# A gated DeltaNet recurrence: the chunk inverse applied to the state's products, with chunks laid out by head halves

## The chip, the core and the metric

One NeuronCore of a Trainium2 chip runs the whole block in one launch. The metric is the device time of that launch in microseconds; the profile shows one execution of it, engine by engine: PE multiplies matrices, DVE and ACT work on rows of up to 128 partitions, POOL makes masks, SP and ACT issue transfers.

## The reference

One layer of a hybrid encoder on 1024 tokens of 1024 numbers. A combined projection feeds two branches, and the branches' outputs are gated, merged, projected back and normed. The change is in the first branch, a gated delta rule of 8 heads (64 wide) in 16 chunks of 64 tokens:

```
m_low = strict_lower(kb @ k.T * decay)          # kb = beta * k, per head and chunk
t_inv = inverse(m_low + I)
w_val = t_inv @ vb;  k_cum = t_inv @ (kb * exp(g))
a_qk  = (q @ k.T) * decay;  q_g = q * exp(g);  k_tail = k * exp(g_last - g)

def step(state, xs):                             # 16 times, one chunk after the other
    u = w_c - k_cum_c @ state
    o = q_g_c @ state + a_c @ u
    state = state * g_last_c + k_tail_c.T @ u
```

The second branch is causal attention with forget gates; it comes later in the program.

## The kernel before, in words

Heads stand in pairs: pair `p` (0 to 3) holds head `p` on partitions 0 to 63 and head `4 + p` on 64 to 127; the half is called `b`. A tile `t` (0 to 7) is 128 tokens, two chunks `c`. Each engine has its program written out by hand, in the order in which it stands; semaphores order the engines against each other. `x` is the chunk's number, `2 * t + c`.

The stages that the change touches, in the order of time:

- **Projections.** `project` (L134) multiplies one 128-row step of a weight tile with 512 tokens, as three matrix products of 128x128 by 512 (L143 to L145). A weight tile is 16 such steps.
- **`kk`** (L1019), after weight tiles 6 and 7: products of keys with keys for the chunk matrices, through `chunk_products` (L1009).
- **The tile stage**, one tile behind each of weight tiles 17 to 24: PE multiplies keys by queries (`chunk_products`, L1014) and transposes keys and values of the tile (L1059, L1062, 128x128); DVE multiplies the scores by the decay (`tile_scores`); ACT copies the transposed keys and values out under three scales (`tile_operands`, L625). Meanwhile DVE inverts all 128 chunk matrices row by row (`substitute`); the result goes to memory and comes back a tile at a time (`load_tt`, L400).
- **The recurrence**, with the last 6.5 weight tiles' steps as filler: `fill(n)` (L1067) issues n projection steps between the small products, so that PE has work while DVE and ACT answer. `keys_through(t)` applies the inverse to the keys of a tile, ACT copies the result back (`take_kct`); `values_through(t)` applies it to the values, in PSUM; `from_state(t, c)` adds the keys' product with the state to that and multiplies queries by the state; DVE copies u out (L903, in `chunk`, L895); `from_values(t, c)` makes the update of the state (L1134) and the second part of the output (L1140); DVE adds it to the decayed state (L900, L907). `o_sums` sums squares of a finished tile's outputs, and ACT norms it (`o_norms`). ACT also evicts the projections (`take_spill`, L614) and makes the output gates (`z_exp`, `z_sigmoid`) of rows that SP loads into `zg` (L412) when the inverse has left that buffer.

All of this stage's small products have 64 rows and 64 columns, in fp32. An operand on partitions 0 to 63 or 64 to 127 and an output on partitions 0 to 63 or 64 to 127 give four places in the PE array, called quarters here; (0,1) is the one that reads the lower half and writes the upper. The loops choose the quarters: in `keys_through` four products in a row go to four quarters, in `values_through` to two in turn, (0,0) and (1,1):

```
for p in range(PAIRS):            # keys_through, L1083
    for b in range(2):
        for c in range(2):        # reads half c, writes half b
            matmul(pa[half_rows(b), c, ...], kt[half_rows(c), p, ...], tinv[half_rows(c), ...])
for p in range(PAIRS):            # values_through, L1093
    for b in range(2):
        for c in range(2):        # reads half c, writes half c
            matmul(pb[half_rows(c), b, ...], tinv[half_rows(c), ...], vt[half_rows(c), p, ...])
```

## Time and profile before

| | us |
|---|---|
| three runs | 986.4, 987.33, 990.15 |
| their median | 987.33 |
| the profiled execution | 986.48 |
| its span, first to last instruction | 984.7 |
| first filler step of the recurrence | 348.43 |
| first instruction of the next block on PE | 482.77 |

Times in the rows are microseconds from the span's start. A fp32 product of this kernel's small kind stands in the trace as two MATMUL records; here they are called passes, so a group of 16 products has x32. The profile merges neighbouring records of a line into one row, with the number at its end; the time behind the start reaches from the first record's start to the last one's end, and the end of a matmul is modelled.

### The profile page before, as it was taken

The numbers are of one execution on the slowest core, as the hardware profiler recorded it, in microseconds if no ns is written. First come the engines' busy times: TensorE is split into PE (matmuls) and PEld (weight loads), VectorE is DVE, ScalarE is ACT, GpSimd is POOL, SyncE is SP. The second block draws the span as 40 slices with busy tenths as digits, with TensorE's granted clock in tenths as the row PEclk, the third lists the DMA queues.
The fourth block names the chain that finished last, engine by engine and source line by source line (L and its number), as shares of the span: only waits on it lengthen the run. The fifth ranks groups of instructions, "written<-read, shape, count | busy, mean of one in ns | idle before, by whom it ended". The sixth has DMA issues, their size and how long they took to land.

```text
span 984.7 us, 15641 instructions
## 1 busy us (share of the span) xinstructions
PE 947.5 (96%) x6288; PEld 724.9 (74%) x6288; DVE 602.7 (61%) x949; ACT 463.8 (47%) x850; POOL 19.7 (2%) x28
## 2 busy tenths in 40 slices
PE   4999999999999999999989989999899999999997
PEld 3778787788888877777766566666666888888886
DVE  7387569799999723333378577776765334237252
ACT  7465654533555335432546637456454624244131
POOL 1000002020000000000000000000000000000000
PEclk9999999999999999999999999999999999999999
DMA  8111351259322661212263333306112531233062
GB/s 253 31 47 43 96 168 46 66 183 205 95 78 90 207 205 55 77 56 87 86 184 99 107 118 119 115 37 199 47 55 79 168 107 53 86 107 107 15 202 84
DMA packets 115039, 104.85 MB, mean 106 GB/s; under 512 B 33488, under 2 KB 95056, under 8 KB 114584
## 3 DMA queue, kind: packets, MB, share of 16 engines
q1 hardware_dynamic: 103304, 80.26, 28.0%
q10 hardware_dynamic: 10512, 19.40, 5.3%
q0 software_dynamic: 1152, 4.19, 1.3%
q8 instruction: 50, 0.82, 0.3%
q14 instruction: 21, 0.17, 0.0%
HBM read 76.84 MB, written 27.00 MB: 105 GB/s over the span
## 4 chain that ended last, share of the span: by engine, by line
PE 42%; DVE 5%; issue 2%; ACT 2%; DVEq 0%; ACTq 0%
PE pj L2107 5%; PE pj L2109 5%; PE pj L2108 5%; PE pc L2238 3%; PE pa L2206 2%; PE pa L2175 1%; PE pj L2118 1%; PE pj L2120 1%; PE pj L2119 1%; DVE pa L1888 1%; PE pb L2264 1%; PE pb L2253 1%; PE pc L2372 1%; PE pb L2372 1%; PE pa L2372 1%
## 5 line engine op out<-in xcount | busy, mean ns | idle before, releaser
L143 PE MATMUL pj<-h_hi,w_hi 128*128 128x512 f32 x504 | 202.5, 402 | 1.7 <-ACT xc L620 1.1
L145 PE MATMUL pj<-h_hi,w_lo 128*128 128x512 f32 x504 | 196.6, 390 | 0.0
L144 PE MATMUL pj<-h_lo,w_hi 128*128 128x512 f32 x504 | 196.5, 390 | 0.0
L143 PEld LDWEIGHTS pj<-h_hi,w_hi 128*128 128x128 f32 x504 | 94.5, 188 | 24.3 <-issue 2.6
L145 PEld LDWEIGHTS pj<-h_hi,w_lo 128*128 128x128 f32 x504 | 94.6, 188 | 20.1
L144 PEld LDWEIGHTS pj<-h_lo,w_hi 128*128 128x128 f32 x504 | 94.7, 188 | 18.3 <-issue 0.2
L2107 PE MATMUL pj<-h_hi,w_hi 128*128 128x512 f32 x248 | 101.9, 411 | 0.3 <-PEq L297 0.3
L2109 PE MATMUL pj<-h_hi,w_lo 128*128 128x512 f32 x248 | 96.9, 391 | 0.0
L2108 PE MATMUL pj<-h_lo,w_hi 128*128 128x512 f32 x248 | 96.7, 390 | 0.0
L620 ACT ACTIVATE xc<-pj 128x512 f32<-128x512 f32 x40 | 23.8, 596 | 92.6 <-PE pj L145 92.1
L2107 PEld LDWEIGHTS pj<-h_hi,w_hi 128*128 128x128 f32 x248 | 46.5, 188 | 18.8 <-issue 9.4
L823 DVE TENSOR_TENSOR zg<-zg,tmp 128x62 f32<-128x62 f32 (+30 forms) x62 | 55.1, 889 | 2.1
L820 DVE TENSOR_TENSOR tmp<-zg 128x62 f32<-128x62 f32 (+30 forms) x62 | 55.1, 889 | 1.7
L131 DVE TENSOR_TENSOR w_lo<-w_raw,w_hi 128x1024 fp32r<-128x1024 f32 x33 | 40.2, 1219 | 23.7 <-ACT w_hi L127 23.7
L2108 PEld LDWEIGHTS pj<-h_lo,w_hi 128*128 128x128 f32 x248 | 46.6, 188 | 10.4 <-issue 1.4
L2109 PEld LDWEIGHTS pj<-h_hi,w_lo 128*128 128x128 f32 x248 | 46.5, 188 | 10.2
L1913 DVE TENSOR_TENSOR fa<-fa 128x512 f32<-128x512 f32 (+3 forms) x80 | 39.0, 528 | 20.8 <-PE pc L2238 13.5
L1621 ACT ACTIVATE fa<-pa,ccol 128x512 f32<-128x512 f32 (+3 forms) x48 | 27.6, 575 | 44.7 <-PE pc L2238 29.1
L794 DVE SCALAR_TENSOR_TENSOR qkv<-xc,cst,qkv 128x1024 f32<-128x1024 f32 x36 | 46.2, 1284 | 1.1
L127 ACT ACTIVATE w_hi<-w_raw 128x1024 fp32r<-128x1024 f32 x33 | 34.9, 1056 | 9.0 <-ACT xc L620 9.0
L1589 ACT ACTIVATE gates<-pj,ngb 128x512 f32<-128x512 f32 x16 | 11.0, 687 | 59.1 <-PE pj L2109 58.9
L2238 PE MATMUL pc<-fa,rv 128*64 128x512 f32 (+3 forms) x192 | 37.8, 501 | 0.0
(345 smaller groups left out, 1883.9 us busy)
## 6 DMA issues: line engine op xcount, KB each, us to landing
w_raw<-in_w_in SPq DMA_DIRECT2D x48, 512.0 KB, 4.2
fox_scratch<-xc ACTq DMA_DIRECT2D x40, 256.0 KB, 2.2
qkv<-in_x SPq DMA_DIRECT2D x8, 512.0 KB, 6.5
fa<-rows_scratch POOLq DMA_DIRECT2D x8, 512.0 KB, 4.8
rv<-fr_scratch SPq DMA_DIRECT2D x16, 256.0 KB, 4.1
ma<-m_scratch SPq DMA_DIRECT2D x8, 512.0 KB, 4.3
rv<-in_w_out SPq DMA_DIRECT2D x8, 512.0 KB, 3.7
w_raw<-in_x SPq DMA_DIRECT2D x8, 512.0 KB, 4.4
```

What stands on the lines that cost most here:

```text
L131: nc.vector.tensor_tensor(w_lo[:, slot], w_raw[:, slot], w_hi[:, slot].bitcast(F32), ALU.subtract).then_inc(w_ready, 1)
L143: nc.tensor.matmul(o, w_hi[:, slot, k], h_hi[:, k, cols], start=(k == 0), stop=False)
L144: nc.tensor.matmul(o, w_hi[:, slot, k], h_lo[:, k, cols], start=False, stop=False)
L145: last = nc.tensor.matmul(o, w_lo[:, slot, k], h_hi[:, k, cols], start=False, stop=(k == KT - 1))
L794: nc.vector.scalar_tensor_tensor(y, src, tap, y, ALU.mult, ALU.add).then_inc(conv_step, 1)
L820: nc.vector.tensor_tensor(part, tm[:, j:j + 1, j + 1:C].broadcast_to([P, j, w]), tm[:, 0:j, j:j + 1].broadcast_to([P, j, w]), ALU.mult).th ...
L823: nc.vector.tensor_tensor(tm[:, 0:j, j + 1:C], tm[:, 0:j, j + 1:C], part, ALU.add).then_inc(m_step, 1)
L1913: nc.vector.tensor_tensor(total[h][hh][:, cols], total[h][hh][:, cols], weight[v % 2][hh][:, cols], ALU.add).then_inc(acc_done, 1)
L2107: nc.tensor.matmul(o, w_hi[:, n % 2, k], h_hi[:, k, cols], start=(k == 0), stop=False)
L2108: nc.tensor.matmul(o, w_hi[:, n % 2, k], h_lo[:, k, cols], start=False, stop=False)
L2109: last = nc.tensor.matmul(o, w_lo[:, n % 2, k], h_hi[:, k, cols], start=False, stop=(k == KT - 1))
L2238: last = nc.tensor.matmul(pv_bank[head_rows(hh), cols], v_tok[:, j, head_rows(hh)], src[:, cols], start=(j == 0), stop=(j == 4 * h + 3), s ...
```

## The change

The inverse is no longer applied to keys and values ahead of the state. For each chunk PE multiplies the raw keys by the state (with the queries' products in between), DVE scales that by a row factor and subtracts it from the scaled values, PE applies the inverse to the difference (`through`, 8 products), and DVE copies u out. `keys_through`, `values_through` and ACT's `take_kct` go, and so do the 64 copies of ACT that scaled the keys; `chunk`, `from_state`, `from_values` and `fill`'s places change. A chunk's data lie by head halves: both heads of a pair at one chunk take the 128 partitions, where one head's two chunks did; pairs 2 and 3 have their halves swapped in some buffers (`side`). Groups go over the four quarters. The transposes of 128x128 become products of 64x64 with the identity, and three kinds of transfers are issued as more and smaller ones: a tile of the inverse as 4 instead of 1 (`load_tt`), `zg` as 8 instead of 4, and the up-projection's weights, in the next block, as 2 per tile.

```diff
                 def load_tt(t):
-                    sp.dma_start(tinv[:, t % 2], tt_tile[t]).then_inc(tt_loaded[t % 2], 16)
+                    for b in range(2):
+                        for c in range(2):
+                            sp.dma_start(tinv[half_rows(b), t % 2, c], tt_chunk[b, 2 * t + c]).then_inc(tt_loaded[t % 2], 16)
-                    sp.dma_start(zg[:, p], fox_dram[(N_FOX + p) * P:(N_FOX + p + 1) * P, :]).then_inc(z_loaded, 16)
+                    for b in range(2):
+                        row = (N_FOX + p) * P + DH * b
+                        sp.dma_start(zg[half_rows(1 - b), p], fox_dram[row:row + DH, :]).then_inc(z_loaded, 16)
-                    sp.wait_ge(wu_mm, t - 1)
-                    sp.wait_ge(kct_mm, t - 1)
+                    sp.wait_ge(u_mm, 2 * t - 2)
...
-                    for p in range(PAIRS):
-                        for b in range(2):
-                            h = PAIRS * b + p
-                            src = pa[:, 0, P * p + DH * b:P * p + DH * b + DH]
-                            nc.scalar.activation(ktail[:, t, p, b], src, ACT.Copy, scale=tok3[:, 1, t, h:h + 1])
-                            last = nc.scalar.activation(kt[:, p, P * t + DH * b:P * t + DH * b + DH], src, ACT.Copy,
-                                                        scale=tok3[:, 0, t, h:h + 1])
+                    for x in (2 * t, 2 * t + 1):
+                        for p in range(PAIRS):
+                            last = nc.scalar.activation(ktail[:, x, p], pa[:, p // 2, chunk_cols(2 * (x % 2) + p % 2)], ACT.Copy,
+                                                        scale=tok3[:, 1, x, p:p + 1])
...
-                def take_kct(t):
-                    act.wait_ge(kct_mm, t + 1)
-                    nc.scalar.activation(kt[:, :, tok_cols(t)].rearrange("p a (c i) -> p c a i", c=2),
-                                         pa[:, :, 0:PAIRS * C].rearrange("p c (a i) -> p c a i", i=C), ACT.Copy,
-                                         scale=-1.0).then_inc(kct_out, 1)
...
-                    nc.vector.tensor_copy(vt[rows, :, tok_cols(t)].rearrange("p a (b d) -> p b a d", b=2),
-                                          pb[rows, :, 0:PAIRS * DH].rearrange("p b (a d) -> p b a d", d=DH)).then_inc(u_done, 1)
+                    nc.vector.tensor_tensor(from_keys, pb[:, 0, 0:PAIRS * DH].rearrange("p (a d) -> p a d", d=DH),
+                                            tok3[:, 0, x].unsqueeze(2).broadcast_to([P, PAIRS, DH]),
+                                            ALU.mult).then_inc(r_step, 1)
+                    dve.wait_ge(r_step, 2 * x + 1)
+                    nc.vector.tensor_tensor(values, values, from_keys, ALU.subtract).then_inc(r_step, 1)
+                    dve.wait_ge(u_mm, x + 1)
+                    nc.vector.tensor_copy(by_bank(values), pb[:, :, U_COL:U_COL + 2 * DH].rearrange("p g (a d) -> p g a d", d=DH)
+                                          ).then_inc(u_done, 1)
                     dve.wait_ge(su_mm, x + 1)
                     dve.wait_ge(s_decay, x + 1)
-                    nc.vector.tensor_tensor(after, s_dec, pc[:, 0, 0:PAIRS * DH].rearrange("p (a d) -> p a d", d=DH),
+                    nc.vector.tensor_tensor(by_bank(after), by_bank(s_dec),
+                                            pb[:, :, S_COL:S_COL + 2 * DH].rearrange("p g (a d) -> p g a d", d=DH),
...
-                def chunk_products(o, t, col, right):
-                    for c in range(2):
-                        cols = slice(P * t + C * c, P * t + C * c + C)
-                        for p in range(PAIRS):
-                            for b in range(2):
+                def key_products(o, t, col):
+                    for p in range(PAIRS):
+                        for b in range(2):
+                            for c in range(2):
+                                cols = chunk_cols(2 * t + c)
                                 last = nc.tensor.matmul(o[half_rows(c), b, col + C * p:col + C * p + C],
-                                                        kt[half_rows(b), p, cols], right[half_rows(b), p, cols],
+                                                        kt[half_rows(b), p, cols], kt[half_rows(b), p, cols],
...
-                        chunk_products(pb, t, 0, qt).then_inc(kq_mm, 1)
-                        for p in range(PAIRS):
-                            last = nc.tensor.transpose(pa[:, 0, P * p:P * p + P], kt[:, p, tok_cols(t)], ident[:, :])
+                        for x in (2 * t, 2 * t + 1):
+                            for p in (0, 2, 1, 3):
+                                for b in range(2):
+                                    last = nc.tensor.matmul(pb[half_rows(side(b, p)), p // 2, chunk_cols(2 * (x % 2) + p % 2)],
+                                                            kt[half_rows(b), p, chunk_cols(x)], qt[half_rows(b), p, chunk_cols(x)],
+                                                            start=True, stop=True)
+                        last.then_inc(kq_mm, 1)
...
+                            for p in range(PAIRS):
+                                for b in range(2):
+                                    last = nc.tensor.matmul(pc[half_rows(b), 0, chunk_cols(PAIRS * (x % 2) + p)],
+                                                            vt[half_rows(b), p, chunk_cols(x)], ident[half_rows(b), half_rows(b)],
+                                                            start=True, stop=True)
...
-                def keys_through(t):
-                    pe.wait_ge(tt_loaded[t % 2], 16 * (t // 2) + 16)
-                    pe.wait_ge(kv_scaled, 2 * NT)
-                    if t >= 2:
-                        pe.wait_ge(ors_done, 2 * t - 3)
-                    for p in range(PAIRS):
-                        for b in range(2):
-                            for c in range(2):
-                                last = nc.tensor.matmul(pa[half_rows(b), c, C * p:C * p + C],
-                                                        kt[half_rows(c), p, head_cols(t, b)],
-                                                        tinv[half_rows(c), t % 2, PAIRS * b + p], start=True, stop=True)
-                    last.then_inc(kct_mm, 1)
-                def values_through(t):
-                    pe.wait_ge(u_done, 2 * t)
-                    for p in range(PAIRS):
-                        for b in range(2):
-                            for c in range(2):
-                                last = nc.tensor.matmul(pb[half_rows(c), b, C * p:C * p + C],
-                                                        tinv[half_rows(c), t % 2, PAIRS * b + p],
-                                                        vt[half_rows(c), p, head_cols(t, b)], start=(p == 0), stop=False,
-                                                        skip_group_check=True)
-                    last.then_inc(wu_mm, 1)
...
+                        pe.wait_ge(kv_scaled, 2 * NT)
                     if c == 0:
-                        pe.wait_ge(kct_out, t + 1)
-                        pe.wait_ge(wu_mm, t + 1)
-                    for p in range(PAIRS):
-                        for b in range(2):
-                            last = nc.tensor.matmul(pb[half_rows(c), b, C * p:C * p + C], kt[half_rows(b), p, cols],
-                                                    now[half_rows(b), p], start=False, stop=True, skip_group_check=True)
-                    last.then_inc(ks_mm, 1)
...
+                            keys = nc.tensor.matmul(pb[half_rows(b), 0, chunk_cols(p)], kt[half_rows(b), p, cols],
+                                                    now[half_rows(b), p], start=True, stop=True)
+                            queries = nc.tensor.matmul(o_banks(t)[half_rows(1 - b), p // 2, chunk_cols(2 * (p % 2) + c)],
+                                                       now[half_rows(b), p], qt[half_rows(b), p, cols],
+                                                       start=(c == 0 and p % 2 == 0), stop=False, skip_group_check=True)
+                    keys.then_inc(ks_mm, 1)
+                    queries.then_inc(qs_mm, 1)
+
+                def through(t, c):
+                    x = 2 * t + c
+                    pe.wait_ge(tt_loaded[t % 2], 64 * (t // 2) + 64)
+                    pe.wait_ge(r_step, 2 * x + 2)
+                    for p in (0, 2, 1, 3):
+                        for b in range(2):
+                            last = nc.tensor.matmul(pb[half_rows(side(b, p)), p // 2, U_COL + DH * (p % 2):U_COL + DH * (p % 2) + DH],
+                                                    tinv[half_rows(b), t % 2, c, p],
+                                                    vt[half_rows(b), p, chunk_cols(x)], start=True, stop=True)
+                    last.then_inc(u_mm, 1)
...
+                            rows = half_rows(side(b, p))
+                            states = nc.tensor.matmul(pb[half_rows(b), p // 2, S_COL + DH * (p % 2):S_COL + DH * (p % 2) + DH],
+                                                      ktail[rows, x, p], vt[rows, p, cols],
+                                                      start=True, stop=True)
+                            outs = nc.tensor.matmul(o_banks(t)[half_rows(1 - b), p // 2, chunk_cols(2 * (p % 2) + c)], vt[rows, p, cols],
+                                                    at[rows, x, p], start=False, stop=True, skip_group_check=True)
+                    states.then_inc(su_mm, 1)
+                    outs.then_inc(au_mm, 1)
...
-                fill(2)
-                keys_through(0)
-                values_through(0)
+                    nc.tensor.matmul(o_banks(t)[:, 0], blk_ones[:, :], vt[:, :, tok_cols(t)], start=True, stop=True).then_inc(ossq_mm, 1)
+
                 for t in range(NT):
-                    fill(2)
+                    fill(1)
                     from_state(t, 0)
                     fill(2)
                     if t:
                         o_sums(t - 1)
+                    through(t, 0)
+                    fill(1)
                     from_values(t, 0)
                     fill(2)
-                    if t + 1 < NT:
-                        keys_through(t + 1)
-                    fill(1)
                     from_state(t, 1)
                     fill(2)
+                    through(t, 1)
+                    fill(2)
                     from_values(t, 1)
-                    if t + 1 < NT:
-                        values_through(t + 1)
-                    fill(3 if t else 1)
+                    fill(2)
```

The order in which PE issues at the start of the recurrence, before (`pj` is the projections' bank, `tmp` holds the inverse, L145 ends a projection step):

```order
L145 MATMUL pj<-h_hi,w_lo 128x512
L143 MATMUL pj<-h_hi,w_hi 128x512
L144 MATMUL pj<-h_lo,w_hi 128x512
L145 MATMUL pj<-h_hi,w_lo 128x512
L1086 MATMUL pa<-tmp,qkv 64x64 x16
L1096 MATMUL pb<-qkv,tmp 64x64 x16
L143 MATMUL pj<-h_hi,w_hi 128x512
```

and now, where L1123 and L1125 are `from_state`'s products with keys and with queries:

```order
L146 MATMUL pj<-h_hi,w_lo 128x512
L144 MATMUL pj<-h_hi,w_hi 128x512
L145 MATMUL pj<-h_lo,w_hi 128x512
L146 MATMUL pj<-h_hi,w_lo 128x512
L1123 MATMUL pb<-state,qkv 64x64
L1125 MATMUL pc<-qkv,state 64x64
L1123 MATMUL pb<-state,qkv 64x64
```

The products with the state stand one filler step behind the last weight tile of the stage before, where four steps and the two groups with the inverse stood ahead of them.

PE from a chunk's products with the state to its next small group, at tile 1, before (L1149 is `o_sums`, L1134 and L1140 are `from_values`):

```order
L1123 MATMUL pc<-qkv,state 64x64 x8
L143 MATMUL pj<-h_hi,w_hi 128x512
L144 MATMUL pj<-h_lo,w_hi 128x512
L145 MATMUL pj<-h_hi,w_lo 128x512
L143 MATMUL pj<-h_hi,w_hi 128x512
L144 MATMUL pj<-h_lo,w_hi 128x512
L145 MATMUL pj<-h_hi,w_lo 128x512
L1149 MATMUL pa<-qkv,blk_ones 128x512
L1134 MATMUL pc<-qkv,big 64x64 x8
L1140 MATMUL pc<-att,qkv 64x64 x8
```

and now (L1137 is `through`; `from_values` follows the last row):

```order
L1125 MATMUL pa<-qkv,state 64x64
L144 MATMUL pj<-h_hi,w_hi 128x512
L145 MATMUL pj<-h_lo,w_hi 128x512
L146 MATMUL pj<-h_hi,w_lo 128x512
L144 MATMUL pj<-h_hi,w_hi 128x512
L145 MATMUL pj<-h_lo,w_hi 128x512
L146 MATMUL pj<-h_hi,w_lo 128x512
L1160 MATMUL pc<-qkv,blk_ones 128x512
L1137 MATMUL pb<-qkv,tmp 64x64 x8
L144 MATMUL pj<-h_hi,w_hi 128x512
L145 MATMUL pj<-h_lo,w_hi 128x512
L146 MATMUL pj<-h_hi,w_lo 128x512
```

A group of 8 products and one filler step now stand between `o_sums` and `from_values`.

DVE at the start of the recurrence, with what each instruction waits for, before (`ebuf` is the gate's buffer, L912 is `z_plus`):

```order
L131 TENSOR_TENSOR w_lo<-w_raw,w_hi 128x1024 [waits w_hi_done]
L893 MEMSET state 128x256
L900 TENSOR_TENSOR state<-state,gl 128x256 [waits s_done]
L903 COPY qkv<-pb 64x2x4x64 [waits ks_mm]
L907 TENSOR_TENSOR state<-state,pc 128x256 [waits s_decay,su_mm]
L912 TENSOR_SCALAR ebuf<-ebuf 128x1024 [waits zexp_done]
L900 TENSOR_TENSOR state<-state,gl 128x256 [waits s_done]
```

and now:

```order
L132 TENSOR_TENSOR w_lo<-w_raw,w_hi 128x1024 [waits w_hi_done]
L901 MEMSET state 128x256
L908 TENSOR_TENSOR state<-state,gl 128x256 [waits s_done]
L913 TENSOR_TENSOR mq<-pb,tok 128x256 [waits ks_mm,kv_scaled]
L917 TENSOR_TENSOR qkv<-qkv,mq 128x4x64 [waits r_step]
L919 COPY qkv<-pb 128x4x64 [waits u_mm]
L923 TENSOR_TENSOR state<-state,pb 128x256 [waits s_decay,su_mm]
L929 TENSOR_SCALAR ebuf<-ebuf 128x1024 [waits zexp_done]
L908 TENSOR_TENSOR state<-state,gl 128x256 [waits s_done]
```

A chunk has five instructions on DVE, where it had three, and two of them (L913 and L917) stand ahead of a product that PE waits to issue.

## Rows read from the trace of the kernel before

**Rows 1.** The page's first part: busy time, share and instructions of the engines.

```profile
PE 947.5 (96%) x6288; PEld 724.9 (74%) x6288; DVE 602.7 (61%) x949; ACT 463.8 (47%) x850; POOL 19.7 (2%) x28
```

**Rows 2.** Busy time by stretch: PE, PEld, DVE, ACT, POOL; granted clock, DMA share, GB/s.

```profile
348.43:475.96 127.53, 127.31 (x1839) 97.79 (x1838) 46.25 (x74) 48.51 (x68) 0.00 (x0) 1.00 0.29 89
```

**Rows 3.** PE in order of time, tile 2 of the recurrence: start, us, what.

```profile
383.17 0.62 PE L1112 MATMUL pb<-state,qkv 64*64 64x64 f32 x13
...
383.68 0.63 PE L1123 MATMUL pc<-qkv,state 64*64 64x64 f32 x15
384.24 0.50 PE L143 MATMUL pj<-h_hi,w_hi 128*128 128x512 f32 x1
...
385.74 1.02 PE L1149 MATMUL pa<-qkv,blk_ones 128*128 128x512 f32 x2
386.69 0.68 PE L1134 MATMUL pc<-qkv,big 64*64 64x64 f32 x16
...
387.76 0.50 PE L143 MATMUL pj<-h_hi,w_hi 128*128 128x512 f32 x1
...
389.35 0.69 PE L1086 MATMUL pa<-tmp,qkv 64*64 64x64 f32 x32
389.97 0.50 PE L143 MATMUL pj<-h_hi,w_hi 128*128 128x512 f32 x1
...
393.53 0.68 PE L1134 MATMUL pc<-qkv,big 64*64 64x64 f32 x16
...
395.54 0.50 PE L143 MATMUL pj<-h_hi,w_hi 128*128 128x512 f32 x1
...
399.17 0.27 PE L1112 MATMUL pb<-state,qkv 64*64 64x64 f32 x2
```

**Rows 4.** PE in order of time: two calls of kk, and the tile stage's group.

```profile
104.50 1.39 PE L1014 MATMUL pb<-qkv 64*64 64x64 f32 x58
...
107.17 0.50 PE L143 MATMUL pj<-h_hi,w_hi 128*128 128x512 f32 x1
...
234.77 0.98 PE L1014 MATMUL pb<-qkv 64*64 64x64 f32 x32
235.67 0.65 PE L1059 MATMUL pa<-ident,qkv 128*128 128x128 f32 x4
...
236.52 0.48 PE L143 MATMUL pj<-h_hi,w_hi 128*128 128x512 f32 x1
```

**Rows 5.** ACT and DVE at the recurrence's start: start, us, what, idle before and releaser.

```profile
348.63 0.60 ACT L620 ACTIVATE xc<-pj 128x512 f32<-128x512 f32 x1 [4.84 <-PE pj L145]
...
350.78 1.23 DVE L131 TENSOR_TENSOR w_lo<-w_raw,w_hi 128x1024 fp32r<-128x1024 f32 x1 [9.05 <-ACT w_hi L127]
352.01 0.27 DVE L893 MEMSET state<- 128x256 f32 x1
```

**Rows 6.** DVE's groups in the recurrence: busy us, mean ns, idle before and releaser.

```profile
L903 DVE COPY qkv<-pb 64x512 f32<-64x512 f32 x16 | 11.0, 689 | 35.9 <-PE pb L1112 35.9
L907 DVE TENSOR_TENSOR state<-state,pc 128x256 f32<-128x256 f32 x16 | 6.7, 421 | 37.6 <-PE pc L1134 37.6
```

**Rows 7.** DVE and PE in order of time: one wait of PE for DVE.

```profile
503.73 0.68 DVE L1860 TENSOR_TENSOR fa<-pj,fa 128x512 f32<-128x512 f32 x1
...
504.47 0.50 PE L2118 MATMUL pj<-ya_hi,up_hi 128*128 128x512 f32 x1 [1.87 <-DVE fa L1860]
```

**Rows 8.** SP, ACT and DVE in order of time: the inverse and the gate's rows come in.

```profile
345.42 0.99 SPq L401 DMA_DIRECT2D tmp<-tt_scratch  x2
...
347.45 3.77 SPq L412 DMA_DIRECT2D zg<-fox_scratch  x4
...
358.48 1.06 ACT L665 ACTIVATE ebuf<-zg 128x1024 f32<-128x1024 f32 x1 [6.94 <-DMA zg<-fox_scratch]
...
359.57 0.69 DVE L912 TENSOR_SCALAR ebuf<-ebuf 128x1024 f32<-128x1024 f32 x1 [2.44 <-ACT ebuf L665]
```

**Rows 9.** Busy time by stretch, columns as in rows 2: a wait of PE and what follows.

```profile
495.00:505.00 10.00, 7.29 (x32) 5.26 (x32) 5.42 (x11) 6.95 (x16) 0.00 (x0) 1.00 0.75 224
505.00:520.00 15.00, 14.57 (x73) 10.62 (x74) 13.51 (x39) 4.97 (x8) 0.00 (x0) 0.89 0.33 111
```

More of the change, by code:

```diff
@@ L685, in spill @@
                         next_hi(n)
-                take_kct(0)
                 for t in range(NT):
@@ L897, in chunk @@
                     now, after = state[:, x % 2], state[:, (x + 1) % 2]
-                    rows = half_rows(c)
+                    values = vt[:, :, chunk_cols(x)]
                     dve.wait_ge(s_done, x + 1)
```

125 lines of the change are left out of this document (63 added, 62 removed).

## The prediction

> **What bounds the kernel now.** The first view to read is the busy time of the engines: PE is busy 96% of the span, DVE 61%, ACT 47% [rows 1]. A share like that is a mean, so the second view is the recurrence by itself: from its first filler step to the end of `o_sums(7)` PE is busy 127.31 of 127.53 us, at the granted clock of 1.00, which is the level of 2.4 GHz [rows 2]. There is no wait to remove here. The stage's time is PE's own issue time, and only shorter issue, or a new wait, changes it. The third view, PE in order of time, says what that issue time is made of [rows 3]. A tile lasts from 383.17 to 399.17, 16.00 us, with 12 filler steps in it.
>
> Three prices come out of those rows. *A filler step:* five take 3.63 us (395.54 to 399.17), two take 1.59 (387.76 to 389.35), so one more costs 0.68 and a stretch between small groups costs 0.23 on top, once. *Small products on two quarters:* 16 take 1.07 us (383.17 to 384.24, and 386.69 to 387.76), 32 in a row take 2.01 (393.53 to 395.54): 0.94 per 16 and 0.13 at the end. *On four quarters:* the 16 of `keys_through` take 0.62 (389.35 to 389.97), with the same end 0.47 for each further 16. So a product costs 0.059 us on two quarters and 0.029 on four.
>
> **The recurrence.** All groups of 16 in the new order take the four quarters in turn; I price them as `keys_through`. Per tile: two `from_state` save 2 x 0.45, two `from_values` 2 x 0.45, `keys_through` goes with its boundary (0.62 + 0.23), `values_through` goes (0.94). Two `through` of 8 products come: 0.24 + 0.15 = 0.39 each, and each parts a stretch of fillers, 0.23. That is -0.90 - 0.90 - 0.85 - 0.94 + 0.78 + 0.46 = -2.35, so 13.65 us per tile and **-18.8 us** for eight.
>
> Whether issue can be that dense is weighed once: `keys_through` starts 32 passes in less than the 0.62 us after which the next step starts, under 20 ns each [rows 3]. The Trainium skill, "TensorE: Matmul & The Clock Gate", Part 1, has the time from one matmul's start to the next never below about 25 ns, however small it is. By that page a group of 16 would last an estimated 0.95 us and `through` 0.55, and the total would be near 994, no change. The trace disagrees with it, at L1086.
>
> Does DVE keep up? It has two more operations per chunk of 128x256; the nearest row is the state's update at 0.421 us [rows 6], and handing a result to PE takes 0.05 (504.41 to 504.47 [rows 7]). From `from_state`'s start: keys done after about 0.68 (group and the tail of a product), 0.05, multiply 0.42, subtract 0.42, hand-overs 0.08: 1.65 us, where PE reaches `through` after 0.62 + 1.59 = 2.21. Slack 0.56. From `through` to `from_values(t, 0)`: 0.39 of group plus about 0.05 of tail, 0.05, the copy 0.42, 0.05 makes 0.96 against 0.39 + 0.91 = 1.30. Slack 0.34, the smallest of the loop. So DVE's 16 x 0.84 = 13.5 us lie beside PE and are costed at nothing; if the fillers did not cover them, the second rival is the price. The copy itself gets shorter (0.689 [rows 6] for 64 rows of 512, now 128 rows of 256). ACT loses `take_kct`; it is 47% busy and PE waits for it nowhere in this stage.
>
> **`kk`.** Its 64 products take 2.67 us now (104.50 to 107.17 [rows 4]) on two quarters; on four 4 x 0.47 + 0.15 = 2.03. Two calls: **-1.3**.
>
> **The tile stage.** Now 1.75 us per tile (234.77 to 236.52 [rows 4]): scores 0.90, eight transposes 0.85. Then: scores 0.47 and keys 0.47 on four quarters, values 0.94 on two (their output half is their input half), end 0.15: 2.03. **+2.2** for eight. ACT's copies of a tile fall from 24 to 16; PE does not wait for ACT here, so nothing for that.
>
> **The start.** PE now issues one filler step (0.78 with its boundary) and then `from_state(0, 0)`, which needs the cleared state. DVE clears it behind its w_lo split, that behind ACT's w_hi, that behind the first spill at 348.63; the clearing ends at 352.01 + 0.27 = 352.28 [rows 5], 3.85 us after the first filler step at 348.43. Before, two groups and four steps covered that. So PE waits 3.85 - 0.78 = 3.07: **+3.1**. Nothing in the new order moves the clearing.
>
> A second wait may follow. On DVE `from_keys(0, 1)` stands behind `z_plus(0)`, this behind ACT's `z_exp(0)`, which waited 6.94 us for `zg` and began at 358.48 [rows 8]. On SP six more issues for two tiles of the inverse now stand ahead of `zg` (about 0.5 each: two took 0.99), and `zg` is eight issues of half the size, not four in 3.77. PE reaches `through(0, 1)` 3.85 + 7.9 us after the first filler step, near 360.3; z_plus ended at 359.57 + 0.69 = 360.26, two DVE operations make it 361.2. That is a wait of 0.9, up to 3.7 if all six issues delay the landing. Also a pause can cost clock: after 2.71 us of idle PE in ten, the granted clock was 0.89 in the next 15 us, part of it at the lower of the two levels, 1.2 GHz: 15 x 0.11 = 1.65 us lost [rows 9]. A lower clock makes PE later and so eats the wait for `zg`; I do not add both. I take **+1.7** for the two together, between 0 and 3.7.
>
> Other transfers: the inverse of later tiles is issued some 20 us ahead of use, and the up-projection's doubled issues (16 more of about 0.5) stand on SP beside 130 us of PE work. Nothing.
>
> **The sum.** The profiled execution took 986.48: -18.8 - 1.3 + 2.2 + 3.1 + 1.7 = -13.1, so 973.4. The median of the runs shown is 0.85 above it; I forecast **974.2** for the median. Own range 968 to 979: the first-tile waits between 0 and 3.7 beyond the clearing, and 10% on the group's saving.
>
> **The rivals.**
>
> *No cost at the start.* The order may give the clearing earlier than I read it, or the lost issue is made up by later slack. Against it: the release chain [rows 5]. It gives 974.2 - 3.1 - 1.7 = 969.4. Chance 0.12.
>
> *The loop becomes the chain's.* If DVE's two operations take 0.7 rather than 0.42 (the copy's mean is 0.689 [rows 6]), the chain to `through` is 2.2 us against 2.21, and that to `from_values` is 1.24 against 1.30; other DVE work in between (gates, norms, splits of weights at 1.23 [rows 5]) then pushes it over. At half a microsecond for each of 16 chunks it gives +8, 982. Against it: 46 of 127 us busy on DVE [rows 2]. Chance 0.13.
>
> *The four quarters do not help (slower).* `keys_through` sends its two row halves to different banks; in the new groups (0,0) and (1,1) write one bank. If that lets only two quarters run at a time, at 1.07 us for 16, a tile loses again 4 x 0.45 in its groups of 16 and 2 x 0.24 in `through`: 2.28 x 8 = 18.2. The tile stage's scores and keys lose 0.94 x 8 = 7.5. `kk` keeps its banks by row half and loses nothing. Together +25.7: about 1000, slower than before. It decides from about 0.044 us a product: 13.1 us over 896 products (512 and 128 in the recurrence, 256 in the tile stage) is 0.015 above 0.029. For it: no row has this mix of banks on four quarters. Against it: L1123 writes one bank from both row halves, and 15 of its passes take 0.63 us, where L1134 with one row half takes 0.68 for 16 [rows 3]; sharing costs nothing there. Chance 0.06; with a part of it, and no change, 0.03. The Trainium skill, "TensorEngine Tiling (Array Packing)", Gotcha 1, says that different row tiles cannot access the same PSUM bank at the same time. By that rule this rival would be the forecast; the trace disagrees at L1123.
>
> **How the numbers follow.** My forecast has 0.66, the start without cost 0.12, the chain 0.13, the quarters 0.09. About half a per cent, 4.9 us, is what a measurement of this kernel can tell from no change, so faster means below 982.4. Forecast and first rival lie below it, the chain's case at the edge with a bit over half of it below: 0.66 + 0.12 + 0.08 = 0.86; the same 0.05 + 0.03 = 0.08; slower 0.06. The range takes in the first two cases and most of the chain's: 967 to 982.
>
> **What would show it.** Right: a tile of the recurrence at 13.6 to 13.7 us, groups of `from_state` and `from_values` at 0.62, `through` at 0.39; `kk` at 2.03 and the tile stage at 2.03; one wait of PE of about 3 us ahead of the first `from_state`, released by DVE's clearing; DVE multiply and subtract near 0.42 and no wait of PE at `through` or `from_values` after the first tile. Wrong: groups near 1 us (quarters), waits of PE for DVE in each chunk (chain), no wait at the start, or a granted clock under 1 over more than the first tile or two.

## The result, and the profile after

| us | before | after |
|---|---|---|
| median of 8 runs | 987.22 | 983.05 |
| ratio, 95% interval | | 0.9945, 0.9926 to 0.9965 |
| the profiled execution | 986.48 | 982.88 |

The changed kernel is faster by 4 to 5 us (4.2 between the medians, 5.4 by the ratio), half a per cent: the forecast's direction and about a third of its size. It lies 4 us above the forecast's own range (968 to 979) and 1 us above the one that takes in the rivals (967 to 982), and it misses the 982.4 below which the forecast would call it faster, though the interval is clear of no change. The two profiled executions differ by 3.6 us where the forecast had 13.1; the ledger says where the other 9.5 us went:

| stretch on PE | forecast | before | after | difference |
|---|---|---|---|---|
| to the first projection step | 0 | 47.31 | 48.38 | +1.07 |
| to the product behind `kk` (with both calls of `kk`) | -1.3 | 119.50 | 118.21 | -1.29 |
| to the first filler step (with the tile stage) | +2.2 | 181.62 | 183.68 | +2.06 |
| recurrence, to the first product of the next block | -14.0 | 134.34 | 127.02 | -7.32 |
| from there to the end | 0 | 501.9 | 503.8 | +1.9 |

The steady state first. The page's first part answers to [rows 1], and PE in order of time, at tiles 2 and 3, to [rows 3] (columns as there):

```profile
PE 938.6 (96%) x6484; PEld 710.2 (72%) x6484; DVE 611.4 (62%) x981; ACT 446.9 (46%) x778; POOL 19.7 (2%) x28
```

```profile
402.67 0.27 PE L1123 MATMUL pb<-state,qkv 64*64 64x64 f32 x1
...
403.30 0.50 PE L144 MATMUL pj<-h_hi,w_hi 128*128 128x512 f32 x1
...
411.48 0.46 PE L1137 MATMUL pb<-qkv,tmp 64*64 64x64 f32 x16
411.87 0.50 PE L144 MATMUL pj<-h_hi,w_hi 128*128 128x512 f32 x1
...
413.48 0.27 PE L1150 MATMUL pb<-qkv,big 64*64 64x64 f32 x1
...
414.10 0.50 PE L144 MATMUL pj<-h_hi,w_hi 128*128 128x512 f32 x1
...
416.39 0.27 PE L1123 MATMUL pb<-state,qkv 64*64 64x64 f32 x1
```

`from_state` takes 0.63 us (402.67 to 403.30), `through` 0.39 (411.48 to 411.87), `from_values` 0.62 (413.48 to 414.10), a tile 13.72 (402.67 to 416.39) where it took 16.00. The same order of time gives the stages before it, which answer to [rows 4]:

```profile
105.55 1.16 PE L1031 MATMUL pb<-qkv 64*64 64x64 f32 x64
...
107.57 0.50 PE L144 MATMUL pj<-h_hi,w_hi 128*128 128x512 f32 x1
...
234.52 0.69 PE L1080 MATMUL pb<-qkv 64*64 64x64 f32 x32
...
236.53 0.50 PE L144 MATMUL pj<-h_hi,w_hi 128*128 128x512 f32 x1
```

`kk` takes 2.02 us, and the tile stage 2.01 (234.52 to 236.53). So far every price of the forecast stands. Of the missing 9.5 us, 6.7 are in the recurrence, and there in its first tile. Busy time by stretch (columns as in [rows 2]: PE, PEld, DVE, ACT, POOL, granted clock, DMA share, GB/s):

```profile
350.27:354.18 3.91, 0.84 (x4) 0.38 (x3) 1.52 (x3) 1.65 (x2) 0.00 (x0) 0.88 0.79 171
354.18:360.24 6.06, 6.06 (x57) 4.11 (x58) 1.68 (x4) 0.00 (x0) 0.00 (x0) 0.51 1.06 277
360.24:364.73 4.49, 4.49 (x77) 3.21 (x76) 0.42 (x1) 0.00 (x0) 0.00 (x0) 1.00 1.06 217
364.73:367.90 3.17, 0.01 (x1) 0.03 (x1) 1.79 (x4) 2.27 (x3) 0.00 (x0) 0.85 0.31 73
367.90:374.00 6.10, 6.10 (x58) 4.60 (x59) 1.83 (x3) 2.62 (x4) 0.00 (x0) 0.52 0.32 90
375.29:470.38 95.09, 95.09 (x1384) 66.24 (x1384) 47.05 (x91) 37.34 (x52) 0.00 (x0) 1.00 0.26 76
```

Read the PE column and the granted clock together: PE stands for 3.07 us, then works 6 us at half speed (a granted clock of 0.51, the 1.2 GHz level), works 4.5 us at full speed, stands for 3.17, and works 6 us at half speed again. From tile 1 on, in 95.09 us, it neither waits nor slows. PE, SP, ACT and DVE in order of time say what it stood for, and answer to [rows 5, 8]:

```profile
344.97 5.22 SPq L422 DMA_DIRECT2D tmp<-tt_scratch  x8
350.23 0.60 SPq L118 DMA_DIRECT2D w_raw<-in_w_in  x1
350.94 5.04 SPq L435 DMA_DIRECT2D zg<-fox_scratch  x8
...
353.85 0.27 DVE L901 MEMSET state<- 128x256 f32 x1
354.18 0.36 PE L1123 MATMUL pb<-state,qkv 64*64 64x64 f32 x1 [3.07 <-DVE state L901]
...
364.84 1.06 ACT L675 ACTIVATE ebuf<-zg 128x1024 f32<-128x1024 f32 x1 [12.25 <-DMA zg<-fox_scratch]
365.93 0.69 DVE L929 TENSOR_SCALAR ebuf<-ebuf 128x1024 f32<-128x1024 f32 x1 [4.51 <-ACT ebuf L675]
366.54 0.42 DVE L908 TENSOR_TENSOR state<-state,gl 128x256 f32<-128x256 f32 x1
366.88 0.42 DVE L913 TENSOR_TENSOR mq<-pb,tok 128x256 f32<-128x256 f32 x1
367.33 0.43 DVE L917 TENSOR_TENSOR qkv<-qkv,mq 128x256 f32<-128x256 f32 x1
367.90 0.70 PE L1137 MATMUL pb<-qkv,tmp 64*64 64x64 f32 x16 [3.17 <-DVE qkv L917]
```

The last six rows are one chain: the gate's rows land, ACT's `z_exp` runs, DVE's `z_plus`, then the second chunk's three operations that stand behind it on DVE, then `through(0, 1)`. From the first issue of the inverse (344.97) to `z_exp` it took 19.9 us; before, 13.1 (345.42 to 358.48).

### The profile page after: what moved, and what is told of

Read it like the earlier page. It is cut to its first block, busy times and chain, and to the rows that moved or that the text cites. A ratio compares the mean times of both kernels' runs of the same rounds, so it can differ in the third digit from the quotient of the medians.

```text
span 981.1 us, 16049 instructions
## 1 busy us (share of the span) xinstructions
PE 938.6 (96%) x6484; PEld 710.2 (72%) x6484; DVE 611.4 (62%) x981; ACT 446.9 (46%) x778; POOL 19.7 (2%) x28
## 4 chain that ended last, share of the span: by engine, by line
PE 42%; DVE 5%; issue 2%; ACT 2%; DVEq 0%; ACTq 0%
PE pj L2116 5%; PE pj L2118 5%; PE pj L2117 5%; PE pc L2247 3%; PE pa L2215 2%; PE pa L2184 1%; PE pj L2127 1%; PE pj L2129 1%; PE pj L2128 1%; DVE pa L1897 1%; PE pb L2273 1%; PE pb L2262 1%; PE pc L2381 1%; PE pb L2381 1%; PE pa L2381 1%
## 5 line engine op out<-in xcount | busy, mean ns | idle before, releaser
L145 PE MATMUL pj<-h_lo,w_hi 128*128 128x512 f32 x504 | 198.3, 393 | 0.0
L145 PEld LDWEIGHTS pj<-h_lo,w_hi 128*128 128x128 f32 x504 | 95.5, 190 | 18.1 <-issue 0.2
L1922 DVE TENSOR_TENSOR fa<-fa 128x512 f32<-128x512 f32 (+3 forms) x80 | 39.1, 528 | 21.4 <-PE pc L2247 13.5
```

The lines of the kernel that those rows point to most:

```text
L145: nc.tensor.matmul(o, w_hi[:, slot, k], h_lo[:, k, cols], start=False, stop=False)
L1922: nc.vector.tensor_tensor(total[h][hh][:, cols], total[h][hh][:, cols], weight[v % 2][hh][:, cols], ALU.add).then_inc(acc_done, 1)
```

## The experiments

Theory A held that the two waits are separate and that the rows' landing sets the second, whatever PE does before it; theory B that the first wait is the cause and the second follows from the clock. Differences between kernels below are mostly of medians from different sets of runs; the kernel before lay between 986.93 and 989.44 in these sets, so such a difference holds to about 2 us.

**The state cleared early.** On DVE the clearing moves ahead of the last w_lo split:

```diff
                 for n in range(N_Z, N_G):
+                    if n == N_G - 1:
+                        nc.vector.memset(state[:, 0], 0.0).then_inc(s_done, 1)
                     if n > N_Z:
                         split_lo(dve, n + 2, n % 2)
...
-                nc.vector.memset(state[:, 0], 0.0).then_inc(s_done, 1)
```

> The changed kernel with one move on DVE: the state is cleared ahead of the last w_lo split, so that the products with the first state do not wait for it. Theory A (two waits in a row, each followed by a stretch at the lower clock, and the second wait ends at the time at which the gate's rows have landed, whatever PE did before): the first wait of 3.07 us and its slow stretch go, PE reaches the second product with the inverse some 6 us earlier and waits there until the same moment, about 9 us instead of 3.2; total within 1 us of the changed kernel, 982 to 983. Theory B (the clearing is the cause, and the second wait only follows from what it does to the clock): the wait at the second product with the inverse stays at 3 us or shrinks, total 977.

Measured: 983.30 us, ratio to before 0.9959 (0.9945 to 0.9974). No change, as theory A said. The waits of PE in the stage (line, what for: us in total, times, longest) show where the 3.07 us went:

```profile
PE pb L1138 <- DVE qkv L918: 8.8, 2, 7.0
```

The wait for the state is gone; 1.8 us stand at `through(0, 0)`, since the first chunk's two operations are still behind that split, and 7.0 at `through(0, 1)`. A wait was moved, not removed.

**The gates one tile later.** ACT's `z_exp` and `z_sigmoid` and DVE's `z_plus` and `z_gate` of pair p go to tile p + 1, each of the four places like this one:

```diff
-                    if t < PAIRS:
-                        z_plus(t)
+                    if 1 <= t <= PAIRS:
+                        z_plus(t - 1)
```

> The changed kernel with the output gates of pair p worked one tile later on ACT and DVE (tiles 1 to 4 instead of 0 to 3), so that no operation of the second chunk stands behind the gate's rows. Theory A: the wait of 3.2 us at the second product with the inverse goes, and with it the slow stretch from 367 to 374, which cost about 3.2; the first wait and its slow stretch stay: 6 us faster, 977. Theory B: the second wait is late values or keys for another reason and stays, no change, 983.

Measured: 975.03 us, 0.9876 (0.9853 to 0.9899): 8 us below the changed kernel by the medians, 7 by the ratios. The waits of PE in the stage:

```profile
PE pb L1123 <- DVE state L901: 3.1, 1, 3.1
PE pb L1137 <- DVE qkv L917: 0.3, 1, 0.3
```

The wait at `through(0, 1)` fell from 3.2 to 0.3 and no slow stretch follows there. Theory B falls. Of the 2 us more than expected, up to 1.7 can be the first slow stretch's, which isn't shown: it lasted 3.4 us in this profile, 6.8 in that of the change, behind the same wait.

**Both.** The two edits together.

> Both moves, the clearing early and the gates one tile later. Theory A: no wait of PE in the first tile, granted clock 1.00 throughout the recurrence, its length from first filler step to the last o_sums 134.3 less 18.8, about 115.5 us; 12 us faster than the changed kernel, about 971. Theory B: about 977.

Measured: 974.28 us, 0.9868 (0.9850 to 0.9885), 3 us more than theory A gave: the 1.8 us at `through(0, 0)` remain, with a slow stretch of 3.4 behind them.

**The rows' issues ahead of the second tile's inverse.**

```diff
                 load_tt(0)
-                load_tt(1)
                 load_tile(29)
...
+                load_tt(1)
                 load_tile(30)
```

> The changed kernel with one move on SP: the four issues for the second tile of the inverse stand behind those for the gate's rows, not ahead. Theory A with the number of issues as the reason that the rows land late: the rows land about 2.6 us earlier, the wait at the second product with the inverse falls from 3.2 to about 0.6, and its slow stretch may go: 2.6 to 5.5 us faster, 977.5 to 980.5. Rival C (the rows land late because the transfers share the memory system with the weight tile, however they are issued): the landing moves by less than 1 us, no change, 983.

Measured: 976.29 us, 0.9890 (0.9873 to 0.9906): 5 to 7 us below the changed kernel, where theory A gave 2.6 to 5.5. From the first issue of the inverse to `z_exp` it took 16.7 us (344.17 to 360.89) where the change has 19.9. PE's wait at `through(0, 1)` fell less than forecast, to 1.8 where 0.6 was expected, but no slow stretch follows it:

```profile
PE pb L1137 <- DVE qkv L917: 1.8, 1, 1.8
```

So the place in the queue costs 3.2 us of lateness. It doesn't say why the rows then still need 13.4 us from their own first issue (11.0 before).

**The rows in two issues.**

```diff
-                for p in range(PAIRS):
-                    for b in range(2):
-                        row = (N_FOX + p) * P + DH * b
-                        sp.dma_start(zg[half_rows(1 - b), p], fox_dram[row:row + DH, :]).then_inc(z_loaded, 16)
+                for b in range(2):
+                    sp.dma_start(zg[half_rows(1 - b)], fox_dram[N_FOX * P:(N_FOX + PAIRS) * P, :].rearrange(
+                        "(p b i) s -> b i p s", p=PAIRS, b=2)[b]).then_inc(z_loaded, 16)
```

> The changed kernel with the gate's rows loaded by two issues on SP (one for each half of the partitions, all four pairs at once), not eight; everything else as in the change, the second tile's inverse ahead of them again. If the number of issues makes the rows late: the issues take about 1.3 us instead of 5.0, the rows land up to 3.7 us earlier, and the total falls by 3 to 7 us, to 976 to 980. If the memory system's rate does (2 MB of rows beside half a MB of weights): the landing moves by less than 1 us and the total stays at 983.

Measured: 984.59 us, 0.9964 (0.9953 to 0.9976). SP and ACT in order of time:

```profile
349.86 1.24 SPq L433 DMA_DIRECT2D zg<-fox_scratch  x2
...
366.07 1.06 ACT L674 ACTIVATE ebuf<-zg 128x1024 f32<-128x1024 f32 x1 [14.53 <-DMA zg<-fox_scratch]
```

Counted from the first issue of the inverse (343.90 here, 344.97 in the change), the rows' issues end after 7.2 us (11.0 in the change), and `z_exp` starts after 22.2 (19.9). PE's wait at `through(0, 1)` grew to 6.5 us. Neither forecast holds as worded, since the landing moved by more than 1 us, and to later; but fewer issues didn't bring the rows earlier, so the number of issues is not it.

**Whole rows, and whole rows with a whole inverse.** The rows in four issues of 128 partitions:

```diff
-                    for b in range(2):
-                        row = (N_FOX + p) * P + DH * b
-                        sp.dma_start(zg[half_rows(1 - b), p], fox_dram[row:row + DH, :]).then_inc(z_loaded, 16)
+                    sp.dma_start(zg[:, p], fox_dram[(N_FOX + p) * P:(N_FOX + p + 1) * P, :]).then_inc(z_loaded, 16)
```

> The changed kernel with the gate's rows loaded as before the change, four issues of 128 partitions each (so the two halves of a pair's rows stand in each other's place; the gates multiply the wrong head's outputs). Eight issues of the inverse still stand ahead. From the first of the rows' issues to the gate's first operation it took 11.0 us in the kernel before, 13.9 in the changed kernel and 16.2 with two issues of half the partitions. If half-partition transfers are the slower ones: 11 us again, the wait at the second product with the inverse falls from 3.2 us to about 0.4, its slow stretch goes: 976 to 980. If not: 13 to 14 us, no change, 983.

and with that a tile of the inverse by one issue:

```diff
-                    for b in range(2):
-                        for c in range(2):
-                            sp.dma_start(tinv[half_rows(b), t % 2, c], tt_chunk[b, 2 * t + c]).then_inc(tt_loaded[t % 2], 16)
+                    sp.dma_start(tinv[:, t % 2].rearrange("p c a i -> p (c a) i"), tt_tile[t]).then_inc(tt_loaded[t % 2], 16)
```

> As the run with whole rows, and a tile of the inverse by one issue too, as before the change (so the chunks of the inverse stand in wrong places; amounts and shapes of the data are the same). This undoes both splits of transfers. From the first issue of the inverse to the gate's first operation 13 us as in the kernel before, against 19.9 in the changed one: no wait at the second product with the inverse and no slow stretch behind it; the first wait of 3.1 us and its stretch stay. 6 to 8 us below the changed kernel, 975 to 977, as with the gates one tile later. If the splits are not the reason, 983.

Measured: 977.07 us, 0.9893 (0.9878 to 0.9908), and 974.16, 0.9878 (0.9859 to 0.9897); the two don't differ clear of their intervals. In both the wait at `through(0, 1)` and its slow stretch are gone; the first wait stays at 3.1. Whole rows in SP's and ACT's order of time:

```profile
349.64 2.44 SPq L433 DMA_DIRECT2D zg<-fox_scratch  x4
...
359.46 1.06 ACT L673 ACTIVATE ebuf<-zg 128x1024 f32<-128x1024 f32 x1 [7.98 <-DMA zg<-fox_scratch]
```

It took 9.8 us from the rows' first issue to `z_exp` (13.9 in the change), with the inverse's eight issues still ahead. With the inverse whole too, it took 13.5 us from the inverse's first issue to `z_exp`, about the 13 expected. Busy time by stretch while the rows come in, in the changed kernel:

```profile
356.00:364.50 8.50, 8.50 (x101) 5.71 (x99) 1.16 (x3) 0.00 (x0) 0.00 (x0) 0.76 1.05 228
```

and with whole rows:

```profile
351.00:358.50 7.50, 5.44 (x86) 3.79 (x89) 3.20 (x6) 0.47 (x1) 0.00 (x0) 0.77 1.03 369
```

Look at the last two columns. The DMA engines are fully taken in both (1.05, 1.03), and move 228 GB/s in one and 369 in the other; it is 374 in the kernel before (350 to 358) and 232 with two issues (353 to 365). Transfers to 64 partitions hold the engines as long and carry less. It isn't the size of the pieces: in the traces' DMA records of these four stretches the gate's rows come in packets of 4096 bytes each time, and a packet took 0.28 to 0.31 us in the two kernels with half-partition transfers, 0.16 to 0.17 in the two with whole ones. The Trainium skill, "SBUF — State Buffer", Door 1, says that DMA bandwidth depends on how many of the memory's ports the partitions reach, that 0 to 63 reach half of them, and, under "Can I just issue two DMAs to hit both halves?", that a second transfer to the other half doesn't make up for it. These runs agree: 228 and 232 against 369 and 374 GB/s.

**No wait in the first tile.** Early clearing, gates one tile later, and the last w_lo split behind the first chunk. Against the kernel with both moves the edit is:

```diff
                     if n == N_G - 1:
                         nc.vector.memset(state[:, 0], 0.0).then_inc(s_done, 1)
-                    if n > N_Z:
+                    elif n > N_Z:
                         split_lo(dve, n + 2, n % 2)
...
                     chunk(t, 0)
+                    if t == 0:
+                        split_lo(dve, N_G + 1, (N_G - 1) % 2)
```

> The changed kernel with the state cleared early, the gates one tile later, and the last w_lo split of DVE behind the first chunk instead of ahead of it: in the run with the first two moves PE still waited 1.8 us at the first product with the inverse, for the first chunk's two operations that stood behind that split, and a slow stretch of 3.4 us followed. Theory A: that wait and the stretch go, the recurrence has neither a wait over 0.3 us nor a granted clock under 1.00; 974.3 - 1.8 - 1.7 = 970.8, and the stretch from the first filler step to the last o_sums is 134.3 - 18.8 = 115.5 less 1.5 at most for the o_sums' place. If the forecast's price of the steady state were wrong, the stretch would not come to 116 even without waits.

Measured: 970.54 us, 0.9818 (0.9799 to 0.9837), the lowest median of all. The one wait of PE that is left in the recurrence is of 0.3 us:

```profile
PE pb L1140 <- DVE qkv L918: 0.3, 1, 0.3
```

Busy time by stretch, from the first filler step over tile 0, and from tile 1 on:

```profile
348.82:362.54 13.72, 13.72 (x200) 9.54 (x198) 5.29 (x11) 3.48 (x5) 0.00 (x0) 1.00 0.96 229
362.54:458.10 95.56, 95.23 (x1384) 66.30 (x1384) 48.94 (x93) 41.45 (x55) 0.00 (x0) 1.00 0.31 86
```

Tile 0 costs 13.72 us, where the change takes 25.02 (350.27 to 375.29). From the first filler step to the next block it is 116.19 us against 134.34 before: -18.15, where the forecast had -18.8 for the steady state. The half-partition transfers are still there and still slow (229 GB/s at a share of 0.96); ACT still waits for them, but PE no longer does.

**The order of the quarters undone.** In `from_state` and `from_values` of that kernel the two kinds of products are parted into loops of their own, and `through` takes `p` in the order 0, 1, 2, 3. The part in `from_state`:

```diff
                             keys = nc.tensor.matmul(pb[half_rows(b), 0, chunk_cols(p)], kt[half_rows(b), p, cols],
                                                     now[half_rows(b), p], start=True, stop=True)
+                    for p in range(PAIRS):
+                        for b in range(2):
                             queries = nc.tensor.matmul(o_banks(t)[half_rows(1 - b), p // 2, chunk_cols(2 * (p % 2) + c)],
```

> The kernel without the waits of the first tile, with the quarters' order in the recurrence undone: from_state issues its 8 products with keys and then its 8 with queries, from_values the 8 of the update and then the 8 of the output, and through takes two quarters and then the other two. Same products, same data. Theory (the quarters carry the gain): each of four groups per tile goes from 0.62 to 1.07 us and through from 0.39 to 0.62, 2.28 us per tile, 18.2 us in all: 989. Rival (the gain came from the products left out, and the order only rearranges them): within 3 us of the kernel it is made from, 971 to 974.

Measured: 976.22 us, 0.9874 (0.9854 to 0.9895): 5.7 more than the kernel it is made from, and neither forecast holds. PE in order of time (L1126 keys, L1130 queries, L1155 and L1161 `from_values`):

```profile
364.25 0.51 PE L1126 MATMUL pb<-state,qkv 64*64 64x64 f32 x10
364.54 0.27 PE L1130 MATMUL pa<-qkv,state 64*64 64x64 f32 x2
364.58 0.28 PE L1126 MATMUL pb<-state,qkv 64*64 64x64 f32 x3
...
365.15 0.50 PE L144 MATMUL pj<-h_hi,w_hi 128*128 128x512 f32 x1
...
368.89 0.47 PE L1155 MATMUL pb<-qkv,big 64*64 64x64 f32 x16
369.20 0.47 PE L1161 MATMUL pa<-att,qkv 64*64 64x64 f32 x16
369.60 0.50 PE L144 MATMUL pj<-h_hi,w_hi 128*128 128x512 f32 x1
```

`from_state` takes 0.90 us (not 1.07) and `from_values` 0.71; `through` 0.40. With 0.28 and 0.09 more, twice per tile, eight tiles, that is 5.9. The program has all keys ahead of all queries, yet queries start at 364.54 while keys still start at 364.58: products for a free quarter begin before earlier ones that wait for a busy quarter. So the order undoes the quarters only in part, and this run doesn't price them. It does show that the order counts: no quarter has more than 4 of the 16 products here, and the group still took 0.90 us where it took 0.62 with the two kinds in turn.

**The keys' products twice.** A run that loads two quarters, whatever the order: each product with keys is issued twice, on that same kernel without waits.

```diff
-                            keys = nc.tensor.matmul(pb[half_rows(b), 0, chunk_cols(p)], kt[half_rows(b), p, cols],
-                                                    now[half_rows(b), p], start=True, stop=True)
+                            for _ in range(2):
+                                keys = nc.tensor.matmul(pb[half_rows(b), 0, chunk_cols(p)], kt[half_rows(b), p, cols],
+                                                        now[half_rows(b), p], start=True, stop=True)
```

> The kernel without the waits of the first tile, with each product of keys with the state issued twice (the second writes the same result again), so that from_state has 24 products: 8 on each of the two quarters (0,0) and (1,1) and 4 on each of the others. If the busiest quarter sets a group's time (one pass in 0.058 us on a quarter, two passes a product): 16 passes on it, 0.93 + 0.15, the group goes from 0.62 to 1.08 us, 0.46 x 16 = 7.4 us: 978. If the number of products sets it (0.029 us each over four quarters): 8 x 0.029 = 0.23 per group, 3.8 us: 974.3.

Measured: 977.92 us, 0.9906 (0.9883 to 0.9929), 7.4 more than the kernel it is made from. A `from_state` by stretch, from its first product to the next filler step:

```profile
378.83:379.96 1.13, 1.13 (x49) 1.06 (x48) 0.96 (x2) 0.67 (x2) 0.00 (x0) 1.00 0.22 79
```

24 products take 1.13 us, against 0.62 for 16. Where the kinds stand in turn, the busiest quarter sets a group's time, not the number of products: 8 products on it cost 1.07 in the layout before [rows 3], and 1.13 here. That the new layout lowers the most loaded quarter from 8 to 4 products is the gain of `from_state` and `from_values`, 1.8 of the 2.3 us per tile; the rest is the groups that went less those that came. One thing isn't parted: the second product writes the same place as the first, and no run has it write another.

**The up-projection's weights whole.** On the kernel without waits, `load_up` as before the change:

```diff
-                    for b in range(2):
-                        to = half_rows(1 - b if tile < KT else b)
-                        sp.dma_start(up_raw[to], up_view[tile // KT][half_rows(b), :, col:col + P]).then_inc(up_loaded, 16)
+                    sp.dma_start(up_raw[:, :, :], up_view[tile // KT][:, :, col:col + P]).then_inc(up_loaded, 16)
```

> The kernel without the waits of the first tile, with the up-projection's weights loaded as before the change, one issue of 128 partitions per tile (the first 8 tiles have the halves of their rows in each other's place). From the first product of the next block to PE's last instruction it took 495.8 us in the kernel before, 496.6 to 497.6 in ten profiles of the changed kernel and its variants, and in the variants a wait of PE for usq of 0.4 to 1.1 us stands there that the kernel before doesn't have. If half-partition transfers of these weights make another load (rv) late: that wait goes, the stretch takes 495.8 to 496.3, and the total falls by 1.0 to 1.5 us, to 969.3. If not: no change, 970.5 and 497.3 for the stretch.

Measured: 970.82 us, 0.9815 (0.9791 to 0.9838), no change. The wait for usq (1.3 us in the kernel without waits) is gone, and so is half of DVE's longest wait for the load before it (3.2 us to 1.5). But the slow stretch near the next block's start lasted 6.8 us in this profile and 3.4 in the other, and PE's stretch took 497.84 us. Inconclusive: the transfers' part is seen in the rows, and the time doesn't show it.

## Why the prediction was wrong

1. **What bounds the stage, and the prices: right.** Groups 0.62 and 0.39, tile 13.7, `kk` 2.02, tile stage 2.01; terms of -1.29 and +2.06 where -1.3 and +2.2 stood. The steady state is worth -18.15 without waits, -18.8 forecast. One reading was loose, without harm to the price: `from_state` before lay on three quarters, not two, with 8 of its 16 products on the busiest.
2. **DVE keeps up: right.** Multiply, subtract and copy take 0.423, 0.426 and 0.425 us by mean, and PE waits for none of them after tile 0. So the chain's rival is refuted, and that its 982 lies near the measured 983 is luck. The groups' 0.62 leaves nothing of another rival, the four quarters that don't help: the keys' products write one bank from (0,0) and (1,1), and the group still takes 0.62.
3. **The clearing: right, but not whole.** The wait was 3.07 us, as worked out. That a pause costs clock was read from [rows 9], but then folded into the next term.
4. **The step that failed is "A second wait may follow", with its +1.7, "between 0 and 3.7".** The recurrence took 10.8 us more than in the kernel without waits (127.02 against 116.19), where 3.1 + 1.7 stood: beside the clearing's 3.1 the step cost about 7.8. (By its own numbers its upper bound was 3.9, 0.9 and six times 0.5.) Two parts of it fell. The first is the time at which the rows land. The extra issues for the inverse were seen, if too small: 4.2 us (5.22 against 0.99), where six at "about 0.5 each" gave 3.0. But "eight issues of half the size" entered as free, and the DMA moved 228 GB/s while they ran, 369 with whole rows. So `z_exp` came 14.6 us after the first filler step, 10.05 before. Four of the inverse's issues moved behind the rows brought the time to 976.29, and whole rows brought it to 977.07, so neither part alone accounts for the lateness. The second part is "A lower clock makes PE later and so eats the wait for `zg`; I do not add both." That held for the first slow stretch: PE stood at `through(0, 1)` for the rows in any case, until 17.63 us after the first filler step (8.73 in the kernel without waits), and with the first wait taken away the total didn't change. But the second wait brought a slow stretch of its own, and the 2.4 us that it cost nothing hid.
5. **"Other transfers" at "Nothing" is open.** The rest of the program took 1.9 us more. In that profile the slow stretch at the next block's start was 6.8 us, 3.4 before, but that can't be the whole cause: in six of the experiments' profiles no slow stretch stands there, and the rest still took 503.4 to 503.6 us against 501.9. The halved weight transfers make a load late too. Neither is settled. The +1.07 at the program's start looks like scatter: that point lies between 46.83 and 48.25 in the other profiles of changed kernels, 47.31 before.
6. **The rival "no cost at the start"** gave 969.4. For the change itself it was wrong, since the start did cost; the kernel without waits took 970.54.

## What to carry to other kernels

When an order moves a dependent operation earlier, follow each queue that it is moved past to what that queue waits for, and price the latest of them: to remove the earlier wait alone gave nothing here, while moving a gate that nobody needed yet gave 7 to 8 us. A transfer split into halves of the partitions is not the same transfer in more pieces: look at its GB/s beside the DMA share. For small products, count them on the busiest part of the array, and issue them to its parts in turn.

## What the runs showed of the hardware that was not expected

- Products of 64x64 for a free quarter start before earlier ones that wait for a busy quarter: queries at 364.54 us, keys that stand ahead of them in the program still at 364.58. The Trainium skill, "TensorE: Matmul & The Clock Gate", Part 3, says that matmuls start and end strictly in program order; the rows of that run disagree for starts.
- Behind the same wait of 3.07 us the slow stretch lasted 6.8 us in the changed kernel's profile and 3.4 in those with the gates later, with the rows ahead, and with whole rows. In the first the clock fell 0.9 us before PE went on, in the other three 0.8 to 1.3 us after. A wait of 1.8 us was followed by a stretch of 3.4 with both moves, and by none with the rows ahead. What decides stays open.
- While loads into 64 partitions ran, the DMA engines' whole time was taken (share 1.05) at 228 GB/s; with loads into 128 it was 369 at a share of 1.03.
- The order alone changes what a group costs: 16 products with 4 on each quarter took 0.62 us with the two kinds in turn and 0.90 one kind after the other.
